# FFN gate branch worked per token tile, column groups 12,12,12,8, and a regrouped end of the down projection

### What does this kernel compute?

```python
n2 = rmsnorm(h, norm_ffn_g)
a, gt = jnp.split(n2 @ w_ffn_up, 2, axis=-1)            # 2048 -> 2 x 5632
gc, ffn_new = causal_dwconv(gt, ffn_prev, ffn_conv_w)   # width 3 along the tokens
ff = (jax.nn.silu(gc + ffn_conv_b) * a) @ w_ffn_down    # 5632 -> 2048
h = h + ff
y = rmsnorm(h, final_norm_g)
```

### What does the change do?

The gate's convolution is done per token tile right after the tile's eviction, and Silu and product of a tile one tile later (`silu_t(*prev)`), so that their keys are per tile. The groups become 12, 12, 12, 8. In the last group the first down block starts with the first 7 of the 8 chunks for four tiles, in four banks; the other three blocks run together by token tile. The two half-tile scalings get a key each for their store, and each store a semaphore of its own.

```diff
-FPARTS = [12, 12, 10, 10]
+FPARTS = [12, 12, 12, 8]
...
+        def conv_t(j, c, i):
+            a_, b_ = GCT[i]
+            wc = C_FW + 3 * c
+            rk_ = [("gte", j, q) for q in range(max(0, i - 1), i + 1)] + ["cst"]
...
+                ts(dv, sl(0), cst[:, wc:wc + 1], ALU.mult, rk_, [("gc", i)])
+                stt(dv, sl(1), cst[:, wc + 1:wc + 2], dv, ALU.mult, ALU.add, rk_ + [("gc", i)], [("gc", i)])
+                stt(dv, sl(2), cst[:, wc + 2:wc + 3], dv, ALU.mult, ALU.add, rk_ + [("gc", i)], [("gc", i)])
+
+        def silu_t(j, c, i):
+            a_, b_ = GCT[i]
+            act(gc[:, a_:b_], gc[:, a_:b_], AF.Silu, [("gc", i), "cst"], [("gc", i)], bias=cst[:, C_FB + c:C_FB + c + 1])
+            tt(actb[:, c % NAS, a_:b_], gc[:, a_:b_], a_sb[j][:, a_:b_], ALU.mult,
+               [("gc", i), ("a_sb", j)], [("actb", c % NAS)])
+        prev = None
         for j in range(2):
...
-            conv3(gc, gte[j], LG, C_FW + 3 * c, ("gte", j), "gc")
...
-            act(gc[:, :], gc[:, :], AF.Silu, ["gc", "cst"], ["gc"], bias=cst[:, C_FB + c:C_FB + c + 1])
-            tt(actb[:, c % NAS, :], gc[:, :], a_sb[j][:, :], ALU.mult, ["gc", ("a_sb", j)], [("actb", c % NAS)])
+                conv_t(j, c, i)
+                if prev is not None:
+                    silu_t(*prev)
+                prev = (j, c, i)
...
+        silu_t(*prev)
         prefetch()
...
             stt(zs, zs, st8[:, ti, 6:7], gfin[:, hf * 1024:(hf + 1) * 1024], ALU.mult, ALU.mult,
-                [("z", ti), ("st8d", ti), "gfin"], [("z", ti)])
-            dma(y[ti * 128:(ti + 1) * 128, hf * 1024:(hf + 1) * 1024], zs, ("y", ti % 2), r=[("z", ti)])
+                [("z", ti), ("st8d", ti), "gfin"], [("z", ti), ("zf", ti, hf)])
+            dma(y[ti * 128:(ti + 1) * 128, hf * 1024:(hf + 1) * 1024], zs, None, r=[("zf", ti, hf)])
...
-            for g in range(2):
+            for g in range(1):
                 blk, rk = next_block()
+                held = []
+                if g == 0:
+                    for ti in range(4):
+                        held.append(bank_of(8))
+                        down_k(blk, rk, p, ti, held[ti], 0, parts[p][1] - 1)
                 for ti in range(9):
-                    down_mm(blk, rk, p, ti, g, True)
+                    down_mm(blk, rk, p, ti, g, True, held[ti] if ti < len(held) else None)
                 prefetch()
-            b2_, k2_ = next_block()
-            b3_, k3_ = next_block()
+            rest = [next_block() for _ in range(3)]
             for ti in range(9):
-                down_mm(b2_, k2_, p, ti, 2, True)
-                down_mm(b3_, k3_, p, ti, 3, True)
+                for g in range(1, 4):
+                    down_mm(rest[g - 1][0], rest[g - 1][1], p, ti, g, True)
                 if ti >= 1:
                     final(ti - 1)
             final(8)
```

More of the change, by code:

```diff
@@ L1227, in build_nc @@
     LG = 1024
-    gte = [t7("gte%d" % i, [128, LG + 2 + 160], key=("gte", i)) for i in range(2)]
-    gc = t7("gc", [128, 1152], key="gc")
+    gte = []
+    for i in range(2):
+        o_ = (t7.off + 63) // 64 * 64
+        gte.append(t7("gte%d" % i, [128, LG + 2 + 160]))
+        for q, (a_, b_) in enumerate([(0, 385), (385, 770), (770, LG + 162)]):
+            P.reg(("gte", i, q), o_ + a_ * 4, o_ + b_ * 4)
+    o_ = (t7.off + 63) // 64 * 64
+    gc = t7("gc", [128, 1152])
+    GCT = [(0, 383), (383, 768), (768, 1152)]
+    for q, (a_, b_) in enumerate(GCT):
+        P.reg(("gc", q), o_ + a_ * 4, o_ + b_ * 4)
     NP = max(FPARTS)
@@ L1273, in up, with sl @@
         bg, bgk = next_block()
+        def conv_t(j, c, i):
+            a_, b_ = GCT[i]
+            wc = C_FW + 3 * c
+            rk_ = [("gte", j, q) for q in range(max(0, i - 1), i + 1)] + ["cst"]
+            regs = [(gte[j][:, a_:min(b_, LG) + 2], gc[:, a_:min(b_, LG)], min(b_, LG) - a_, False)]
+            if b_ > LG:
+                regs.append((gte[j][:, LG + 2:LG + 162].rearrange("p (s t) -> p s t", s=16),
+                             gc[:, LG:LG + NS].rearrange("p (s t) -> p s t", s=16), 8, True))
+            for (sv, dv, L, smp_) in regs:
+                def sl(k):
+                    return sv[:, :, k:k + L] if smp_ else sv[:, k:k + L]
+                ts(dv, sl(0), cst[:, wc:wc + 1], ALU.mult, rk_, [("gc", i)])
[7 more added lines that the diff above has]
+        prev = None
         for j in range(2):
@@ L1277, in up @@
             gts = gte[j][:, LG + 2:LG + 162].rearrange("p (s t) -> p s t", s=16)
-            cp(gts[:, :, 0:2], spg[pb][:, cl, :].rearrange("p (s r) -> p s r", s=16), [("spg", pb)], [("gte", j)])
+            cp(gts[:, :, 0:2], spg[pb][:, cl, :].rearrange("p (s r) -> p s r", s=16), [("spg", pb)], [("gte", j, 2)])
             for i, (t0, tn) in enumerate(NTH):
@@ L1282, in up @@
                 pn = min(tn, LG + 2 - t0)
-                act(gte[j][:, t0:t0 + pn], ps[:, bank, 0:pn], AF.Copy, [PSB(bank)], [("gte", j)])
+                act(gte[j][:, t0:t0 + pn], ps[:, bank, 0:pn], AF.Copy, [PSB(bank)], [("gte", j, i)])
                 if pn < tn:
                     act(gts[:, :, 2:10], ps[:, bank, pn:tn].rearrange("p (s t) -> p s t", s=16), AF.Copy,
-                        [PSB(bank)], [("gte", j)])
-            conv3(gc, gte[j], LG, C_FW + 3 * c, ("gte", j), "gc")
-            cp(gcol[pb][:, cl, 0:2], gte[j][:, LG:LG + 2], [("gte", j)], [("gcol", pb)])
-            cp(gcol[pb][:, cl, 2:NCOL].rearrange("p (s r) -> p s r", s=16), gts[:, :, 8:10], [("gte", j)], [("gcol", pb)])
-            act(gc[:, :], gc[:, :], AF.Silu, ["gc", "cst"], ["gc"], bias=cst[:, C_FB + c:C_FB + c + 1])
-            tt(actb[:, c % NAS, :], gc[:, :], a_sb[j][:, :], ALU.mult, ["gc", ("a_sb", j)], [("actb", c % NAS)])
+                        [PSB(bank)], [("gte", j, i)])
+                conv_t(j, c, i)
+                if prev is not None:
+                    silu_t(*prev)
+                prev = (j, c, i)
+            cp(gcol[pb][:, cl, 0:2], gte[j][:, LG:LG + 2], [("gte", j, 2)], [("gcol", pb)])
+            cp(gcol[pb][:, cl, 2:NCOL].rearrange("p (s r) -> p s r", s=16), gts[:, :, 8:10], [("gte", j, 2)], [("gcol", pb)])
+        silu_t(*prev)
         prefetch()
@@ L1295, in up, with down_k @@
             load_spg(p + 2)
-    def down_mm(blk, rk, p, ti, g, last):
+    def down_k(blk, rk, p, ti, bank, k0, k1):
         c0, n = parts[p]
-        bank = bank_of(8)
-        for kc in range(n):
+        for kc in range(k0, k1):
             s = (c0 + kc) % NAS
@@ L1303, in down_mm @@
                kc == 0, kc == n - 1, rk + [("actb", s)], [PSB(bank)])
+    def down_mm(blk, rk, p, ti, g, last, bank=None):
+        n = parts[p][1]
+        if bank is None:
+            bank = bank_of(8)
+            down_k(blk, rk, p, ti, bank, 0, n)
+        else:
+            down_k(blk, rk, p, ti, bank, n - 1, n)
         zs = z[ti][:, g * 512:(g + 1) * 512]
```

### What did one profiled run look like?

How to read it: one execution, slowest core, us unless ns; L and a number is a source line. 1 busy time by engine, 2 the same in 40 slices (tenths; PEclk the granted TensorE clock), 3 DMA queues, 4 the chain that set the end, 5 groups by cost and what they waited for, 6 DMA issues and landing times.

```text
span 2853.0 us, 38450 instructions; the slowest of 8 cores (2817.8 to 2853.0 us)
## 1 busy us (share of the span) xinstructions
PE 2618.0 (92%) x14552; PEld 1401.4 (49%) x14552; DVE 968.6 (34%) x1642; ACT 701.5 (25%) x1313; POOL 155.9 (5%) x293
## 2 busy tenths in 40 slices
PE   3889998988887999998999998999999999999882
PEld 1344544444444555554555445555455545545430
DVE  3453114242425444322211224334234323433323
ACT  2443043433323111221011133221022102202221
POOL 0000000000000000000000000000000000000000
PEclk9778899999999999998999999999999999999996
DMA  7160234443533666677444533443444344335323
GB/s 185 32 164 15 47 61 94 111 104 82 126 91 72 165 142 160 145 160 201 67 68 67 124 60 56 68 70 56 76 74 67 58 78 78 55 62 87 62 52 118
DMA packets 86509, 260.97 MB, mean 91 GB/s; under 512 B 8020, under 2 KB 9684, under 8 KB 82854
## 3 DMA queue, kind: packets, MB, share of 16 engines
q0 software_dynamic: 41616, 148.98, 32.8%
q1 hardware_dynamic: 44712, 109.53, 11.3%
HBM read 361.45 MB, written 45.99 MB: 143 GB/s over the span
## 4 chain that ended last, share of the span: by engine, by line
PE 85%; DVE 5%; ACT 3%; DMA 3%; issue 3%; SPq 0%; DVEq 0%; ACTq 0%; POOL 0%; POOLq 0%
PE ps L335 83%; PE ps L338 1%; DVE a_og L361 1%; DMA y<-a_z 1%; DMA a_xb<-xp 1%; DMA a_S<-sgla 1%; DVE a_z L361 1%; DVE a_npT L351 0%; ACT a_Sbf L348 0%; DMA ring<-wflat 0%; DVE a_nT L351 0%; ACT a_xno L348 0%; ACT a_Ap L348 0%; DVE a_z L351 0%; DVE a_Bp L633 0%
## 5 line engine op out<-in xcount | busy, mean ns | idle before, releaser
L335 PE MATMUL ps<-a_nT,ring 128*128 128x385 bf16 (+4 forms) x4224 | 728.5, 334 | 0.1
L335 PE MATMUL ps<-a_n2T,ring 128*128 128x384 bf16 (+1 forms) x4224 | 692.5, 326 | 7.5 <-DVE a_gte L365 2.5
L335 PEld LDWEIGHTS ps<-a_nT,ring 128*128 128x128 bf16 x4224 | 419.9, 100 | 300.2 <-issue 14.4
L335 PEld LDWEIGHTS ps<-a_n2T,ring 128*128 128x128 bf16 x4224 | 410.6, 97 | 288.6 <-issue 11.4
L335 PE MATMUL ps<-ring,a_actb 128*128 128x512 bf16 x1584 | 348.0, 383 | 22.8 <-DMA ring<-wflat 11.7
L376 POOL DMA_DIRECT2D ring<-wflat x288 | 155.1, 539 | 2594.9 <-PE ps L335 1543.5
L335 PEld LDWEIGHTS ps<-ring,a_actb 128*128 128x128 bf16 x1584 | 156.1, 99 | 213.7 <-issue 30.8
L351 DVE TENSOR_TENSOR a_z<-a_z,ps 128x512 f32<-128x512 f32 x180 | 122.5, 687 | 300.2 <-PE ps L335 294.1
L361 DVE SCALAR_TENSOR_TENSOR a_S<-a_S,a_dls,ps 128x512 f32<-128x512 f32 x128 | 95.5, 746 | 270.5 <-PE ps L335 251.8
L355 DVE TENSOR_SCALAR a_gc<-a_gte,sb_sb_cst 128x1024 f32<-128x1024 f32 x88 | 45.9, 521 | 381.9 <-ACT a_gte L348 377.2
L348 ACT ACTIVATE a_a_sb<-ps 128x384 bf16<-128x384 f32 x132 | 64.5, 488 | 366.9 <-PE ps L335 363.0
(11 more groups left out here) (138 smaller groups left out, 1760.2 us busy)
## 6 DMA issues: line engine op xcount, KB each, us to landing
ring<-wflat POOLq DMA_DIRECT2D x280, 512.0 KB, 5.9
a_S<-sgla SPq DMA_DIRECT2D x64, 512.0 KB, 5.6
o_glas<-a_S SPq DMA_DIRECT2D x64, 512.0 KB, 3.5
a_xb<-xo SPq DMA_DIRECT2D x9, 1024.0 KB, 7.4
a_z<-xo SPq DMA_DIRECT2D x9, 1024.0 KB, 13.6
y<-a_z SPq DMA_DIRECT2D x18, 512.0 KB, 2.8
a_xb<-xp SPq DMA_DIRECT2D x8, 1024.0 KB, 15.4
o_glap<-a_U SPq DMA_DIRECT2D x4, 512.0 KB, 2.8
```

The costliest lines, as they stand in the source:

```text
L335: P.op("pe", lambda e: e.matmul(out, lhsT=lhsT, rhs=rhs, start=start, stop=stop), reads=r, writes=w)
```

### How fast was the old version?

| | |
|---|---|
| time, median of 3 runs | 2830.89 us (2829.79 to 2832.49) |
| profiled execution, its own time | 2854.49 us |
| its span on the slowest core (core 2) | 2853.0 us |
| spans of the 8 cores | 2817.8 to 2853.0 us |
| PE busy | 2618.0 us, 92% |
| DVE busy | 968.6 us, 34% |
| ACT busy | 701.5 us, 25% |
| chain that ended last, PE's share | 85% |

### What did the forecast say?

TensorE was taken to bound the FFN up to the last gate tile, then VectorE's rounds the end. The end saves 63 us, less 16 us for 72 moved matmuls: net about 47 us, so 2784 us, range 2772 to 2796 us.

### Faster or slower?

Run time went down by 1.5%.

| | us |
|---|---|
| before, median | 2830.34 |
| after, three executions | 2786.15, 2786.22, 2789.01 |
| ratio after / before | 0.9847 (95% interval 0.9828 to 0.9866) |

The change takes 43 us off (1 - 0.9847 of 2830.3; the interval is 38 to 49 us). In some executions of every kernel here the cores of one die were granted a lower clock (three of the new kernel's six took 2941.9 to 3201.7 us): they are left out of the times, and as the profiled execution of the new kernel is one of them (cores 4 to 7 at 0.92), its rows are read from core 3 of the other die (2781.6 us, clock 0.979).

What follows compares the result with a forecast made beforehand.

Steps and rivals of the forecast that it cites:

- A false dependency on an in-order engine: Last stage, VectorE: each tile's second-half scaling waits 2.78 us for the first half's store; the change removes that wait.
- The product's wait: TensorE's one wait for the gate product, 9.45 us ahead of the last down projection; 28 held matmuls would cover it.
- The groups: Last group: the 11.66 us wait for weights goes; against it, 72 matmuls, 16 us, move to the third group.
- Three blocks by tile in place of two: Last stage: each tile gains a third add, which waits for the square of the one before, 1.59 us.
- that end: From 2695.5 us to the span's end at 2853.0 us, 157.5 us before the change; claimed to save 63 us.
- seven rounds: VectorE's token tiles in the last stage: 7.7 us each in place of 8.91 us, seven of them 54 us.
- the last scaling and store: After VectorE's seven rounds: some 7 us, ending near 2790 us before the moved matmuls are counted.
- the way to 2717.03 us: Lead-in to VectorE's rounds: a block of 72 matmuls 16.4 us, two tiles 11 us, first `final` some 6 us.
- The 16 us: Cost of 72 matmuls moving from the last group to the third, where TensorE is full; set against the 63 us.
- The way to be slower: FFN: small operations hold banks, TensorE waits over 1.1 us in each of 44 chunks, 48 us or more; slower 0.02.
- The rival that fell: Set up for the experiments: TensorE's two lost waits, 9.45 and 11.66 us, and clock made the gain; no chance given.

### Why was the prediction right, and where it was off?

**The main cause.** The end of the kernel is a stage in which VectorE goes through nine token tiles in a fixed round: adds, scaling in two halves, store. Before the change the second half's scaling waited for the first half's store, because both carried the key of the whole row of `z` (keys are the names by which the program orders its operations), although they touch different halves. These were 28.4 us of waits in nine tiles. With only the stores untied in the old kernel the time fell by 25 us (ratio 0.9912, 0.9896 to 0.9928), and with only the stores tied again in the new one it rose by 24 to 29 us. (Keys and semaphores of the stores were changed together in both.) Of the 43 us that the whole change took off, this is the largest part.

**A false dependency on an in-order engine was the price, as forecast.** The store took 2.8 us (median) from issue to landing, and VectorE stood still for as long, the next tile's adds included. The Trainium skill (TensorE: Matmul & The Clock Gate, "Architectural detail: the array is 16× 32×32, not 1× 128×128") states that VectorE's queue is strictly first in, first out; the trace agrees, since no later add passed the waiting scaling. The Trainium skill (DMA: Bandwidth & Descriptors, "Anatomy of one DMA — SWDGE (gpsimd) path") gives a transfer about 2.0 us of fixed time plus its bytes at 436 GB/s, as an estimate 3.2 us for 512 KB; it says so of transfers issued by GpSimd, these are issued by SyncE, and the trace of the kernel before has 2.6 to 4.0 us.

**The product's wait.** The prediction had the last wait for the product, 9.45 us, covered by 28 held matmuls (the first 7 of 8 chunks of four token tiles, which need no last product) and by the work per tile. The trace shows a gap of 0.36 us left. With the product over all tokens again and no matmuls held, the wait was 8.7 us and the time 9 us up (0.9880 against 0.9847, intervals that just overlap). The two parts divide in the traces: from the first matmul of the last down projection to the end it is 97.0 us in the new kernel, 102.9 us with the product over all tokens, and 107.7 us with no matmuls held as well. The first step is more than its wait of 4.2 us because TensorE came out of the wait at a lower granted clock (0.63 in the next 4.1 us) and lost 1.6 us more; the prediction had no such term. By the time alone the first step is 8 us (0.9877), and the difference to 5.9 us is open. In the other 43 chunks TensorE had no wait for VectorE or ScalarE in the new kernel; whether the work by tile gained or lost a few us there is not shown.

**The groups.** The prediction netted the lost wait for weights (11.66 us) and the shorter last group against 72 matmuls, 16 us, that move to where TensorE is full. The groups alone measured 4 us (0.9986, 0.9976 to 0.9996). The wait for weights looked like 11 us to be had; in that run it was replaced by 8.0 us of waits for banks that VectorE had not freed. The stretch from the first matmul of the last down projection to the end was 21.4 us shorter, but it started some 15 us later, since 72 more matmuls stood ahead of it. The groups were measured only with the stores tied; what they are worth without the stores' waits was not run.

**Three blocks by tile in place of two** were forecast as a longer round behind an earlier start. With two again, everything else new, the ratio was 0.9843 (0.9829 to 0.9857), against the new kernel's 0.9847: no gain and no loss that the runs show.

**The sum.** In the times, stores 25, groups 4 and the product's wait 9 us make 38 us of the measured 43 (38 to 49). From the first matmul of the last down projection to the end, where the cores agree more closely, the three make 24.5, 21.4 and 10.7 us, 56.6 of the 58.2 us by which the stretch became shorter (155.2 to 97.0); of the 21.4 us some 15 only moved ahead of it.

The prediction took that end to shrink by 63 us, to 94.5 us, and took off 16 us for the matmuls moved ahead: 47 us, where 43 were measured. Its mechanism was right. The new end is 97.0 us on every core read, 2.5 us more than forecast: seven rounds of 7.97 us (2717.03 to 2772.85) for 7.7 make 1.9 us, the last scaling and store 8.7 us for 7, and the way to 2717.03 us 32.4 us for the 33.4 forecast. A round is longer because the waits for squares are 0.92 to 1.04 us and not always 0.92, and because the two scalings in a row take 2.67 us and not twice 1.28. The term that was mis-sized most is the end of the old kernel, read on core 2. Counted from its first down matmul it is 159.6 us there, so that the forecast 63 us holds on that core (62.6); but cores 0 to 3, at granted clocks of 0.958 to 0.969 over their spans, took 160 to 166 us, and cores 4 to 7 of the same execution (0.969 to 0.973) 155.2 us, so that the end shrank by 58 us and not 63. The 16 us agree with what was seen: with the groups alone the last down projection started 15 us later, in the new kernel 13 us, with spreads of 8 to 16 us between cores.

**The way to be slower** was that many small operations would hold banks and stop TensorE in each of the 44 chunks. The new kernel's core 3 has only two waits for banks, 4.2 us together, both in the last stage, and VectorE was busy 27 of 100 us in the middle of the FFN.

**The rival that fell** was that TensorE's waits and clock made the gain. With the stores untied alone, TensorE kept 9.4 and 10.8 us of waits and the time still fell 25 us. The clock has a small share: behind each of the two waits of the old kernel the granted clock was 0.50 (2705 to 2709 and 2758 to 2763.8 us on core 2), with 10 and 14 matmuls of 0.4 us in place of 0.2 us. In the new kernel, which has neither wait, it was 1.00 from 2684 to 2720 us. In the new kernel's last stage its granted clock is 0.77 and it is busy 29 of 62 us, while VectorE's chain sets the pace.

### What carries over to other kernels?

In the last stage of a kernel, find the engine whose round repeats per tile and read what stands inside that round; a wait on another engine, however long, counts only by how much earlier the rounds can start without it. Keys or semaphores that cover a whole buffer tie a store to the next write of its other half, and on an in-order engine everything behind it waits too: give each half its own. Before work is moved out of the last group to cure a wait there, subtract what it costs where it lands: here curing a wait of 11.7 us in this way was worth 4 us (1 to 7).

### What was not expected?

Tying the stores again brought back 27.5 us of waits and left the other two lines of VectorE's waits at exactly 13.8 and 9.7 us: nothing else on VectorE took up any of the slack. And the wait for squares alone, 13.8 us in 14 times, is now larger than any wait that TensorE has left (4.2 us); by the program it comes from the same whole-row key of `z` (the next add writes other columns than the square reads), and freeing it was not tried.
